# HGRN heads: where ScalarE takes the logarithm of the next head's first half

## The edit

The call that takes the logarithm of the next head's first half, `act_h_ln(e, h + 1, 0)`, stands in slot 0 behind the exponentials, and no longer in slot 1 between the SiLU and the square. No computation, buffer or wait is altered; seven heads (0 to 6) have the call.

```diff
@@ act_h, slot 0 (u == 0)
                     act_h_exp(e, h, 1)
                     act_h_expn(e, h, 1)
+                    if h < 7:
+                        act_h_ln(e, h + 1, 0)
                     if n:
                         act_h_sq(e, p)
@@ act_h, slot 1 (u == 1)
                     act_h_Sb(e, p)
                     for m in work:
                         act_h_silu(e, m)
-                    if h < 7:
-                        act_h_ln(e, h + 1, 0)
                     act_h_sq(e, p)
```

## What the kernel has to compute

```
f    = lb + (1 - lb) * sigmoid(hf)          # hf: one projection of the layer's input, per head 128 columns
logf = log(f)
k    = 1 - f
# chunk by chunk, for each of 8 HGRN heads:
G     = cumsum(logf)
A     = (q * exp(G)) @ (k * exp(-G)).T, causal
o     = A @ v + (q * exp(G)) @ S
S     = exp(GL) * S + (k * exp(GL - G)).T @ v
y     = rms(o) * norm_g * silu(hz)
```

## Where the time went without the edit

| what | value |
|---|---|
| time, median of 3 runs | 929.52 us (925.37 to 936.12) |
| the profiled execution's own time, its span | 926.91 us, 925.3 us |
| spans of the 8 cores | 915.6 to 925.3 us |
| mean granted TensorE clock of the cores | 0.977 to 0.986 of full speed |
| TensorE matmul busy | 808.6 us (87%) |
| VectorE busy | 613.5 us (66%) |
| ScalarE busy | 513.7 us (56%) |
| GpSimd busy | 265.7 us (29%) |
| chain that ended last, by engine | PE 56%, DVE 18%, ACT 11%, DMA 7%, issue 6% |

### Profiler output for the unedited kernel

One profiled execution on the slowest core, in us unless ns is written; L12 is line 12 of the kernel. 1 busy time (PEld: TensorE's weight loads), 2 busy tenths in 40 slices (PEclk: granted clock), 3 DMA queues, 4 the chain that ended last, 5 costly groups with the idle time before them and its releaser, 6 DMA issues.

```text
span 925.3 us, 17852 instructions; the slowest of 8 cores (915.6 to 925.3 us)
## 1 busy us (share of the span) xinstructions
PE 808.6 (87%) x6699; PEld 486.1 (53%) x6699; DVE 613.5 (66%) x1299; ACT 513.7 (56%) x1008; POOL 265.7 (29%) x413
## 2 busy tenths in 40 slices
PE   1288998989898999898898899889988998889996
PEld 0234655655655556564565466546654665344442
DVE  4176567777766766875777667766776676465555
ACT  2277766666969687665556455645564554222222
POOL 2162011222251314234444323441344253201000
PEclk9999999999999999999999999999999999999999
DMA  8997423534383645433555424542363676645452
GB/s 161 203 270 136 65 50 92 97 92 97 95 176 87 137 87 134 107 118 94 141 116 137 116 83 114 127 123 86 104 126 109 131 157 144 186 143 172 142 173 94
DMA packets 80581, 116.18 MB, mean 126 GB/s; under 512 B 5554, under 2 KB 63454, under 8 KB 78832
## 3 DMA queue, kind: packets, MB, share of 16 engines
q1 hardware_dynamic: 68528, 88.29, 31.8%
q0 software_dynamic: 10816, 26.24, 18.6%
q10 hardware_dynamic: 1152, 0.52, 0.2%
HBM read 105.46 MB, written 35.81 MB: 153 GB/s over the span
## 4 chain that ended last, share of the span: by engine, by line
PE 56%; DVE 18%; ACT 11%; DMA 7%; issue 6%; POOL 2%; SPq 0%; ACTq 0%; DVEq 0%; POOLq 0%
DMA arena<-xp 4%; PE bC L2336 3%; PE bC L560 3%; PE bD L2336 3%; PE bA L1585 3%; PE bB L2336 3%; PE bA L2336 3%; DVE mixT L933 3%; PE bB L1585 3%; PE bA L560 2%; PE bD L560 2%; PE bD L1585 2%; PE bB L560 2%; DMA oCs<-arena 2%; PE bC L1585 2%
## 5 line engine op out<-in xcount | busy, mean ns | idle before, releaser
L2026 DVE SCALAR_TENSOR_TENSOR arena<-arena,gbc,bUT 128x514 f32<-128x514 f32 x60 | 44.7, 746 | 52.9 <-PE bUT L1683 52.9
L2036 DVE SCALAR_TENSOR_TENSOR arena<-arena,gbc,bUT 128x512 f32<-128x512 f32 x64 | 47.5, 742 | 31.0 <-PE bUT L1699 31.0
L500 POOL TENSOR_TENSOR arena<-arena 64x1024 bf16<-64x1024 bf16 x8 | 15.1, 1885 | 179.6 <-DVE arena L1034 179.6
L1888 ACT ACTIVATE arena<-arena 128x256 bf16<-128x256 f32 x64 | 26.7, 417 | 68.2 <-DVE arena L2030 68.2
L1566 POOL TENSOR_TENSOR arena<-arena 128x4 f32<-128x4 f32 (+1 forms) x20 | 18.8, 942 | 120.6 <-DVE arena L2092 120.6
L560 PE MATMUL bC<-hT,wbuf 128*128 128x512 bf16 (+1 forms) x216 | 48.1, 362 | 3.2 <-DVE hT L220 1.6
L1503 POOL CAST arena<-arena 128x512 bf16<-128x512 f32 x64 | 39.2, 613 | 38.0 <-DMA arena<-sC 37.9
L508 POOL TENSOR_TENSOR arena<-arena 128x2048 f32<-128x2048 f32 (+1 forms) x10 | 29.2, 2919 | 72.8 <-DVE arena L1056 72.8
L560 PE MATMUL bA<-hT,wbuf 128*128 128x512 bf16 (+1 forms) x200 | 43.6, 356 | 7.1 <-DVE hT L220 2.5
L1535 POOL TENSOR_TENSOR mixT<-arena 128x512 bf16<-128x512 f32 (+1 forms) x40 | 38.4, 984 | 33.2 <-DVE arena L2257 33.1
L824 ACT ACTIVATE arena<-arena 128x128 bf16<-128x128 f32 x128 | 42.8, 393 | 4.3 <-DVE arena L1007 3.9
(11 more groups left out here) (508 smaller groups left out, 2251.3 us busy)
## 6 DMA issues: line engine op xcount, KB each, us to landing
arena<-sC SPq DMA_DIRECT2D x64, 256.0 KB, 3.0
oCs<-arena SPq DMA_DIRECT2D x64, 256.0 KB, 3.2
mixT<-rsd SPq DMA_DIRECT2D x8, 1056.0 KB, 7.2
wbuf<-xp SPq DMA_DIRECT2D x16, 512.0 KB, 3.8
wbuf<-w_h POOLq DMA_DIRECT2D x12, 512.0 KB, 7.8
ohs<-arena SPq DMA_DIRECT2D x6, 1024.0 KB, 5.2
arena<-xp SPq DMA_DIRECT2D x10, 512.0 KB, 12.1
hT<-w_out POOLq DMA_DIRECT2D x8, 512.0 KB, 9.1
```

Of the source, the lines that this page charges most:

```text
L2026: e.scalar_tensor_tensor(out=Cst, in0=Cst, scalar=gbc[:, 4 * (j - 1) + i, hm:hm + 1], in1=U, op0=ALU.mult, op1=ALU.add)._wait_ge(s["mU_p"] ...
L2036: e.scalar_tensor_tensor(out=Cin[r % 3], in0=Cin[r % 3], scalar=gbc[:, 16 + b, hm:hm + 1], in1=bUT.rearrange("p (a b) -> p a b", a=2)[:, : ...
```

## On the chip

Faster: a run takes 1.4% less time than it did.

The changed kernel is faster by 1.4%: the ratio of its time to that of the kernel before is 0.9864, with a 95% interval of 0.9815 to 0.9913. On the kernel before's median of 928.22 us that is 915.6 us. Two of its four runs (987.60 and 1019.05 us), and one of the first experiment's (1000.54 us), are left out of the comparison, as the four cores of one die had a granted clock of 0.82 to 0.89 in them. The other two took 915.83 and 912.42 us, and the first of these is the profiled one.

What follows compares the result with a forecast made beforehand. TensorE was taken to bound the heads, 37.5 of some 40 us each. Its 1.24 us wait and about 0.5 us of VectorE's, against some 0.2 us for late copies, net 1.5 us, seven times 10.5 us: 919 us, range 912 to 926.

Steps and rivals of the forecast that it cites:

- That the logarithm is free in slot 0: Slot 0, behind exponentials: the logarithm needs no table load, and its 1.24 us fit ScalarE's 1.23 us wait for TensorE.
- That TensorE's bank wait goes: Slot 2: the tanh could start 3.8 us earlier, so TensorE's 1.24 us wait for its bank is gone.
- That VectorE wins about 0.5 us: TensorE's later 0.53 us wait for VectorE, whose mix had waited 0.57 us for ScalarE's square: about 0.5 us saved a head.
- That the later copies cost 0.2 us in each head: Slot 1: tanh and state copies come 1.28 us later, the copies ending within some 0.2 us of the output matmuls.
- the way by which the prediction had the kernel become slower: Slot 0 gains a load, late copies hold TensorE 1.28 us in seven heads: 9 us against 6 won, 933 us; chance 0.04.
- The other part: Slot 0, in the case for a slower kernel: the moved logarithm brings a table load there too.
- That it happens seven times: HGRN heads: the net gain of 1.5 us a head comes seven times, 10.5 us.
- That the rest only starts earlier: Stages behind the heads: they only start earlier; no further gain or loss is claimed there.

Runs made afterwards that it cites:

- the first experiment: Changed kernel plus a one-column logarithm into an unused tile between SiLU and square in slot 1, heads 0 to 6; ratio to the kernel before 0.9919, 920.3 us.

## Looking back

### Why the prediction was right in its direction, and where its sum was off

**The main cause.** A head is worked in slots 0 to 4, and its length is taken here as the distance of two stores of a head's state. In the kernel before, the logarithm at its old place in slot 1 stood between SiLU and square, with a table change ahead of it and another ahead of the tanh that follows. Those 1.28 + 1.24 + 1.28 = 3.8 us sat in a chain of ScalarE without a pause, from slot 1's tanh to slot 3, and made it late for two consumers: TensorE waited 1.24 us for slot 2's tanh to free a bank of PSUM, and VectorE's mix (the product that takes up a head's output) 0.57 us for a square. A third load, ahead of the SiLU, did not go but moved ahead of slot 1's tanh, where the chain begins. Behind the exponentials the logarithm needs no load (the trace goes from an exponential at 265.85 us straight to the logarithm at 266.96 us) and fills a pause of 1.23 us. A regular head (3 to 5 of 0 to 7) became 2.08 us shorter (40.77 to 38.69 us), and from the store of head 0 to that of head 6 it was 10.7 us, the whole gain in the cores' spans (10.1 us). With the early logarithm kept and a second one put back at the old place, so that the table changes and its time were there again, 1.93 of the 2.08 us were lost again. With a logarithm of one column there, which brings only the table changes, it was 1.08 us, and with a copy of 1.05 us there, which brings none, nothing.

The Trainium skill, page "ScalarE: Activation LUTs", section "Table sets: the hidden batching unit", has the rule behind it: one set of functions holds both exp and ln, and calls are to be grouped by set, not by function. The trace agrees: an exponential, the logarithm and no load between them, against two loads of 1.28 us when it stood between SiLU and tanh.

**That the logarithm is free in slot 0: right.** It takes 1.23 us there, ends at 268.2 us, and the square behind it starts at 268.29 us with no wait. VectorE's keys, which come next, are not later for it: ScalarE waited for them for 4.57 us behind that square before and waits 4.55 us now.

**That TensorE's bank wait goes: right, with the size too small.** It was put at 1.24 us, the wait that the trace of the kernel before has there, which counts only from the end of the matmul ahead. From the first matmul of slot 2's gate projection to the first of its query projection it was 283.49 - 278.16 = 5.33 us before and is 281.11 - 277.19 = 3.92 us now, 1.41 us less.

**That VectorE wins about 0.5 us: the size nearly right, from the wrong wait.** The prediction took TensorE's wait of 0.53 us for VectorE's copy of the keys (L1034), ahead of the state matmuls of slot 3, and laid it to the mix that had waited 0.57 us for ScalarE's square. That wait is still there, with 0.53 us. What went is one just ahead of it, of 0.50 us for VectorE's query product (L1015), ahead of the score matmuls. The kernel before, and then the changed one:

```profile
293.59 0.40 PE L673 MATMUL bS<-arena,mixT 128*128 128x128 bf16 x4 [0.50 <-DVE arena L1015]
294.52 0.40 PE L606 MATMUL bUT<-arena 128*128 128x128 bf16 x4 [0.53 <-DVE arena L1034]
```

```profile
290.54 0.40 PE L673 MATMUL bS<-arena,mixT 128*128 128x128 bf16 x4
291.46 0.40 PE L606 MATMUL bUT<-arena 128*128 128x128 bf16 x4 [0.53 <-DVE arena L1034]
```

That two waits in a row were of nearly one size is luck. From slot 2's query projection to the state matmuls of slot 3 it was 11.03 us and is 10.35 us, 0.68 us less, so that 1.41 + 0.68 = 2.09 us make up the 2.08 us of a regular head. A copy of 1.04 us put into slot 2 alone, behind the tanh and ahead of the square, cost 0.37 us a head and brought 0.21 us of the wait for the query product back, so this part exists apart from the bank wait. With a one-column logarithm and its two table changes at the old place the whole 0.68 us was lost again.

**That the later copies cost 0.2 us in each head: wrong.** In the regular heads slot 1 has the length it had (6.75 and 6.76 us between the same two matmuls). The 0.2 us was there: the output matmuls that read the copies of the state started 0.33 us behind the group ahead of them instead of 0.11 us. But right behind them TensorE had waited 0.25 us for VectorE, and that wait went. In heads 1 and 2, which are longer (44.69 and 46.00 us) and where ScalarE's pause before slot 1's tanh is up to 8.7 us, TensorE gets there first and is held by the whole load. In head 2, TensorE's timeline on core 5, before and then changed:

```profile
192.96 0.40 PE L639 MATMUL bD<-identb,mixT 128*128 128x128 bf16 x4 [1.41 <-ACT arena L774]
```

```profile
192.86 0.40 PE L639 MATMUL bD<-identb,mixT 128*128 128x128 bf16 x4 [2.69 <-ACT arena L774]
```

That is 1.28 us more, the length of the load. Up to this matmul head 2 is 1.29 us longer than it was, and from there to its store 2.39 us shorter. Heads 1 and 2 won 1.2 and 1.1 us instead of 2.08 us. So the load that delays the tanh and the copies in slot 1, part of the way by which the prediction had the kernel become slower, did act, but in two heads and not in seven. The other part, a table load in slot 0, did not come.

**That it happens seven times: wrong.** Head 0 won nothing: its store was issued 125.5 us after the start before and 126.1 us now. From 94 to 126 us the trace of the kernel before has no wait of TensorE for ScalarE at all, only two for VectorE (0.67 and 0.28 us). The forecast sum was 7 x 1.5 = 10.5 us. The measured one, heads 1 to 6, is 1.2 + 1.1 + 2.04 + 2.07 + 2.08 + 2.36 = 10.9 us on core 5: a head too many and too little a head nearly cancel, which is luck. The kernel took 915.6 us where 919 us were forecast; of the 3.4 us between, the heads explain only some tenths, and 1.3 us come from the kernel before, which the forecast had at 929.52 us and the comparison at 928.22 us. The interval of the ratio alone is 4.5 us wide on either side.

**Two numbers beside the sum.** TensorE was said to be busy for 37.5 of some 40 us a head; in a head of 40.77 us it is 38.24 us. The way to a slower kernel was priced with 6 us won against 9 us lost. For the 6 us there is no working; TensorE's wait of 1.24 us, seven times, is 8.7 us, and with that the case would have been a kernel hardly changed.

**That the rest only starts earlier: right.** From the store of head 7 to the end it was 507.0 us and is 507.3 us, with 6 to 10 us between the cores of either kernel.

### What to carry to other kernels

Look for the places where two functions of one ScalarE table stand apart with another table between them; moving one beside the other took away two loads a head here, and a third one changed its place. Then count what it is worth by slack, not by busy time: of 3.8 us taken out of ScalarE's chain 2.08 us of a regular head reached the end, 1.05 us of copy put back cost nothing, and what counts is by how much each consumer had waited. Check for each such wait that what stands behind it in the trace is the work that will move: of two waits for VectorE in a row only the one that hung on ScalarE went. Count the heads (or tiles) in which the wait really stands in the trace, and look at the irregular ones by themselves, as the load that moved to where TensorE was already waiting held it for the whole 1.28 us in two heads.

### What the runs showed of the hardware

A table load of 1.28 us is placed directly ahead of the function that needs it and does not run during the wait before it: ahead of slot 1's tanh ScalarE stood idle for 4.55 us and loaded only then. Seen at the old place, a change costs its 1.28 us and no more: SiLU ended at 277.91 us, the load started at 277.92 us, and the logarithm at 279.22 us. The Trainium skill, page "ScalarE: Activation LUTs", section "What ACT_TABLE_LOAD costs", gives 1283 ns for the load, which the trace confirms, and about 1380 ns of drain beside it, which this trace does not show: 279.22 - 277.91 = 1.31 us lie between the two functions, and the measurement decides.

The stretch between the stores of head 6 and head 7 took 31.4 us on all cores of the kernel with both parts put back, but 33.0 us before. TensorE's granted clock from 370 to 385 us was 1.00 there on all 8 cores (2.4 GHz throughout), and 0.89 to 0.96 before, with part of the time at 1.2 GHz, although TensorE's instructions are the same and it was 1.00 from 230 to 370 us in both. In the changed kernel one core had 1.00 and 31.4 us there, the others 0.77 to 0.89 and 32.8 to 33.4 us. Over the six profiled kernels of this study it is the same without exception: the 14 cores with 1.00 took 31.4 us, the 34 others, with 0.77 to 0.96, took 32.8 to 34.4 us. What decides whether the fall comes was not tried and stays open. It is worth 1.4 to 3.0 us.
